# Rows of the model in pairs: another split of the gate and up weights over the partitions

## What was changed

Step k of gate and up no longer takes every eighth row. The 1024 rows are now four blocks of 256, and in block a partition p holds the two rows 256a + 2p and 256a + 2p + 1, which lie as 4 KB in one piece. So a partition reads four runs of 4 KB, each 512 KB after the last, where it read one of 16 KB; what it holds fills the same bytes on chip. The features of the normalised rows are written in the new order, and the router's weights are loaded in it, each of the two tensors in two transfers for every layer.

```diff
--- before.py
+++ after.py
@@ -65,6 +65,8 @@
 TURNS_PLACE = [len(range(place, E, PLACES)) for place in range(PLACES)]
 TURNS_SLOT = [TURNS_MIX + TURNS_PLACE[s // 3] for s in range(RING)]
 UNIT = KD * 512
+
+PAIR = 2
 
 SLOTS = 32
 ROUNDS = S // SLOTS
@@ -483,11 +485,17 @@
             def weights_of(index, i):
 
                 name = ("w_exp_gate", "w_exp_up", "w_exp_down")[i]
-                order = "o (k p) n -> p (o k) n" if i == 2 else "o (p k) n -> p (o k) n"
-                return A[name].rearrange("l e a b -> (l e) a b")[ds(index, 1), :, :].rearrange(order, p=P)
+                rows = A[name].rearrange("l e a b -> (l e) a b")[ds(index, 1), :, :]
+                if i == 2:
+                    return rows.rearrange("o (k p) n -> p (o k) n", p=P)
+                return rows.rearrange("o (a p b) n -> p (o a) (b n)", p=P, b=PAIR)
+
+            def by_row(tile):
+
+                return tile.rearrange("p (a b) n -> p a (b n)", b=PAIR)
 
             def late_home(i):
-                return late_down if i == 2 else late_gu[:, i, :, :]
+                return late_down if i == 2 else by_row(late_gu[:, i, :, :])
 
             def expert(l, e, i):
 
@@ -495,7 +503,7 @@
                     sp.dma_start(late_home(i), weights_of(l * E + e, i)).then_inc(late_in[i], 16)
                 else:
                     s = 3 * (e % PLACES) + i
-                    sp.dma_start(kw(s) if i == 2 else kn(s), weights_of(l * E + e, i)).then_inc(slot_in[s], 16)
+                    sp.dma_start(kw(s) if i == 2 else by_row(kn(s)), weights_of(l * E + e, i)).then_inc(slot_in[s], 16)
 
             cols = [C_DV, C_DQ, C_DK, C_WQ] + [C_GATE + 512 * i for i in range(4)]
 
@@ -615,10 +623,11 @@
                 pool.sem_inc(pool_marks, 1)
                 pool.dma_start(bias_t[:, :, :], bass.AP(scratch, 0, [[1, P], [2 * S, HEADS], [1, SPAN]])).then_inc(bias_in, 16)
 
-                pool.dma_start(w_r[:, l:l + 1, :, 0:GROUPS], A["w_router_group"][l:l + 1, :, :].rearrange(
-                    "o (p k) n -> p o k n", p=P)).then_inc(router_in, 16)
-                pool.dma_start(w_r[:, l:l + 1, :, RG:RW], A["w_router_expert"][l:l + 1, :, :].rearrange(
-                    "o (p k) n -> p o k n", p=P)).then_inc(router_in, 16)
+                for lo, hi, name in ((0, GROUPS, "w_router_group"), (RG, RW, "w_router_expert")):
+                    home = w_r[:, l:l + 1, :, lo:hi].rearrange("p o (a b) n -> p (o a) b n", b=PAIR)
+                    rows = A[name][l:l + 1, :, :].rearrange("o (a p b) n -> p (o a) b n", p=P, b=PAIR)
+                    for i in range(PAIR):
+                        pool.dma_start(home[:, :, i, :], rows[:, :, i, :]).then_inc(router_in, 16)
 
                 pool.dma_start(sub_row, A["diff_subln"][l:l + 1, :].broadcast_to((P, P))).then_inc(sub_in, 16)
 
@@ -869,7 +878,7 @@
                         for k in range(OUT_HELD, KD):
                             m = wout(k, t, half)
                         m.then_inc(wout_done, 1)
-                pe.wait_ge(router_in, l * 32 + 16 * 3)
+                pe.wait_ge(router_in, 16 * (2 * PAIR * (l + 1) + 1))
                 pe.wait_ge(router_pad, 2)
                 router(0, range(KD // 2))
                 transposes(l, 1, 1)
@@ -1452,8 +1461,9 @@
                     merge_lo(j)
 
                 dve.wait_ge(gain_ffn_in, l * 16 + 16)
-                def by_feature(a, order, half):
-                    return a.rearrange("q " + order + " -> q p k", k=KD)[:, half * (P // 2):(half + 1) * (P // 2), :]
+                def by_row_of(a, order, half):
+                    v = a.rearrange("q (" + order + ") -> q a b p", p=P, b=PAIR)
+                    return v[:, half * (KD // PAIR // 2):(half + 1) * (KD // PAIR // 2), :, :]
                 for t in range(TT):
                     for half in range(2):
                         n = 2 * t + half + 1
@@ -1461,8 +1471,8 @@
                         c = slice(half * 512, half * 512 + 512)
                         dve.scalar_tensor_tensor(x[:, t, c], (psS, psT)[t][:, half, :], 0.5, x[:, t, c], ALU.mult, ALU.add).then_inc(x_added, 1)
                         dve.wait_ge(x_added, l * ADDS_LAYER + (X_LOADED + n))
-                        m = dve.tensor_tensor(by_feature(h[:, t, :], "(k p)", half), by_feature(x[:, t, :], "(p k)", half),
-                                              by_feature(gain_ffn[:, :], "(p k)", half), ALU.mult)
+                        m = dve.tensor_tensor(by_row_of(h[:, t, :], "a b p", half), by_row_of(x[:, t, :], "a p b", half),
+                                              by_row_of(gain_ffn[:, :], "a p b", half), ALU.mult)
                     m.then_inc(h_ready, 1)
                     if t == 0:
                         copy_hT(l, 0)
```

## What the kernel has to compute

```
for l in range(2):
    x = x + merged_attention(rms_norm(x, norm_mix[l])) @ w_out[l]
    t = rms_norm(x, norm_ffn[l])                    # 256 x 1024
    g_logits = t @ w_router_group[l] + b_rg         # 1024 x 4
    e_logits = t @ w_router_expert[l] + b_re        # 1024 x 32
    # top-1 group, then top-2 experts of that group, softmax weights
    for e in range(32):                             # tokens routed to e
        hid = silu(t_e @ w_gate[l, e]) * (t_e @ w_up[l, e])   # 1024 x 512 each
        y_e = hid @ w_down[l, e]                    # 512 x 1024
    x = x + weighted sum of the y_e
out = rms_norm(x, norm_final)
```

## Where the time went without the edit

| what | value |
|---|---|
| time, median of 3 | 1378.73 us (1378.1 to 1378.85) |
| the profiled execution | 1380.99 us, span 1379.1 us |
| TensorE matmul, busy | 975.1 us (71%) |
| TensorE weight load, busy | 683.4 us (50%) |
| VectorE, ScalarE, busy | 427.4 us (31%), 332.9 us (24%) |
| mean granted TensorE clock | 0.882 |
| read from memory | 470.91 MB |
| chain that ended last | DMA 46%, PE 29%, queue of SyncE 11%, DVE 8%, ACT 5% |
| packets | 81151 in all, 64414 of them under 8 KB |
| gate into ring | 44 issues of 2048 KB, 34.4 us to landing (median) |
| up into ring | 44 issues of 2048 KB, 30.8 us to landing |
| down into ring | 44 issues of 2048 KB, 34.5 us to landing |

### Profiler output for the unedited kernel

One profiled execution on the slowest core, in us unless ns is written; L12 is line 12 of the kernel. 1 busy time (PEld: TensorE's weight loads), 2 busy tenths in 40 slices (PEclk: granted clock), 3 DMA queues, 4 the chain that ended last, 5 costly groups with the idle time before them and its releaser, 6 DMA issues.

```text
span 1379.1 us, 21837 instructions
## 1 busy us (share of the span) xinstructions
PE 975.1 (71%) x9653; PEld 683.4 (50%) x9653; DVE 427.4 (31%) x845; ACT 332.9 (24%) x758; POOL 11.5 (1%) x24
## 2 busy tenths in 40 slices
PE   5988997755666655466599889786665566655556
PEld 4987885432433423233498788643342333333223
DVE  4577663211112111101356767521111111111111
ACT  4457532110101101010345763311010101101002
POOL 2000000000000000000000000000000000000000
PEclk9999998987789889888899999898888888899885
DMA  9943366999999999999993354599999999999991
GB/s 300 374 170 122 139 260 271 424 422 417 423 421 420 420 424 419 420 422 419 381 317 123 123 197 185 222 422 418 421 423 420 420 422 420 418 424 420 419 404 44
DMA packets 81151, 473.45 MB, mean 343 GB/s; under 512 B 3985, under 2 KB 6126, under 8 KB 64414
## 3 DMA queue, kind: packets, MB, share of 16 engines
q1 hardware_dynamic: 79472, 466.45, 83.3%
q0 software_dynamic: 1488, 5.48, 1.4%
q10 hardware_dynamic: 94, 0.07, 0.0%
HBM read 470.91 MB, written 1.07 MB: 342 GB/s over the span
## 4 chain that ended last, share of the span: by engine, by line
DMA 46%; PE 29%; SPq 11%; DVE 8%; ACT 5%; issue 1%; DVEq 0%; ACTq 0%
DMA ring<-in_w_exp_up_dram 45%; SPq L498 11%; PE psT L754 8%; PE psA L666 2%; PE psA L667 2%; PE psA L668 2%; ACT h L1024 2%; ACT gate_hi_r L1074 1%; DVE ring_r L1389 1%; PE psA L834 1%; PE psA L835 1%; PE psA L836 1%; PE psS L896 1%; DVE h L1334 1%; DVE h L1303 1%
## 5 line engine op out<-in xcount | busy, mean ns | idle before, releaser
L1597 DVE TENSOR_TENSOR late<-moe,psT 128x128 f32<-128x128 f32 x64 | 18.4, 288 | 539.4 <-ACT moe L1200 539.4
L754 PE MATMUL psT<-ring,late 128*32 128x256 f32 x1408 | 112.8, 490 | 98.9 <-DMA ring<-in_w_exp_up_dram 98.9
L754 PE MATMUL psT<-ring,hT 128*32 128x256 f32 x1408 | 100.9, 450 | 78.5 <-DMA ring<-in_w_exp_up_dram 77.3
L1200 ACT ACTIVATE moe<-psT 128x128 f32<-128x128 f32 x64 | 17.8, 278 | 538.5 <-PE psT L754 538.5
L754 PEld LDWEIGHTS psT<-ring,late 128*32 128x32 f32 x1408 | 62.4, 140 | 148.3 <-issue 137.1
L668 PE MATMUL psA<-hT_hi_r,ring_r 128*128 128x256 f32 x448 | 126.8, 283 | 0.0
L754 PEld LDWEIGHTS psT<-ring,hT 128*32 128x32 f32 x1408 | 57.7, 129 | 119.3 <-issue 102.4
L1602 DVE COPY hT<-psT 32x256 f32<-32x256 f32 x128 | 54.3, 424 | 163.3 <-PE psT L762 162.4
L762 PE MATMUL psT<-ring,late 128*32 128x256 f32 x1408 | 85.1, 382 | 16.5 <-ACT late L1202 16.5
L754 PE MATMUL psT<-late 128*32 128x256 f32 x640 | 52.4, 499 | 49.7 <-DMA late<-in_w_exp_up_dram 49.7
L668 PEld LDWEIGHTS psA<-hT_hi_r,ring_r 128*128 128x128 f32 x448 | 86.1, 192 | 0.0
(11 more groups left out here) (303 smaller groups left out, 1586.3 us busy)
## 6 DMA issues: line engine op xcount, KB each, us to landing
ring<-in_w_exp_gate_dram SPq DMA_DIRECT2D x44, 2048.0 KB, 34.4
ring<-in_w_exp_up_dram SPq DMA_DIRECT2D x44, 2048.0 KB, 30.8
ring<-in_w_exp_down_dram SPq DMA_DIRECT2D x44, 2048.0 KB, 34.5
late<-in_w_exp_up_dram SPq DMA_DIRECT2D x21, 2048.0 KB, 30.6
late<-in_w_exp_gate_dram SPq DMA_DIRECT2D x21, 2048.0 KB, 34.2
late<-in_w_exp_down_dram SPq DMA_DIRECT2D x21, 2048.0 KB, 34.4
ring<-in_w_in_dram SPq DMA_DIRECT2D x16, 2048.0 KB, 21.8
ring<-in_w_out_dram SPq DMA_DIRECT2D x4, 2048.0 KB, 8.0
```

The source lines that it names most:

```text
L754: m = pe.matmul(psT[SLOTS * g:SLOTS * (g + 1), b, 0:2 * P], x_cols(k), gu[:, :, k, g * P:(g + 1) * P], start=(k == 0), stop=(k == KD - 1))
L1200: act.activation(sg[:, :], psT[:, e % 2, 0:P], ACT.Silu).then_inc(sg_ready, 1)
L1597: dve.tensor_tensor(hid[:, :], sg[:, :], psT[:, e % 2, P:2 * P], ALU.mult).then_inc(hid_ready, 1)
```

## A guess before measuring

The prediction took weight transfers to bound both expert stages. Shorter gate and up packets would add 22 us as read, or 36 us with blur removed, other terms about nothing, giving 1407 us, range 1388 to 1422.

## Timing with the edit

Slower: a run takes 1.7% more time than it did.

| | before | after |
|---|---|---|
| time, median | 1378.79 us (1378.1 to 1379.52, 4 runs) | 1402.16 us (1399.73 to 1402.95, 4 runs) |
| ratio | | 1.0166, 95% interval 1.0149 to 1.0184 |
| profiled execution, its span | 1380.99 us, 1379.1 us | 1402.95 us, 1401.0 us |
| chain that ended last, DMA | 46% | 48% |
| VectorE multiplication of the normalised rows, one | 1.08 us | 0.69 us |

The kernel is slower by 23.4 us. The page of the changed kernel has these lines on its transfers: rate in 40 slices, packets, and the issues with their size and the median time to landing.

The account below looks back on a forecast made before the run.

Parts of the forecast that it names:

- What bounds the kernel: Both expert stages: weight transfers bind, DMA engines busy all the time at 421 GB/s, one expert every 15 us.
- The price of a packet: Expert stages: down's 4 KB packets moved 409 and 411 GB/s, gate and up's 16 KB packets 427 and 423.
- a queue which still holds several units leaves no gap: Weight transfer queue: issues may block earlier with more packets queued, but no gap in the transfers follows; no time added.
- The sum: Gate and up transfers, 575 us of 862 us in the expert stages: slower packets add 22 to 36 us.
- The upper end: Gate and up transfers: with the windows' blur taken out, 428 GB/s falling to 403 adds 6%, 36 us.
- The reordered multiplication: Multiplication of the normalised rows, eight instructions of 1.08 us: worth a microsecond at most either way.
- The way to be not slower: Expert stages: rate differences are a window artefact, 427 GB/s throughout, about 1369 us; faster by over 0.2% given 0.12.

## Review

### Why the prediction was right

The change was forecast to be slower, 1407 us in a range of 1388 to 1422; it measured 1402.16 us, 23.4 us or 1.66% above the 1378.79 us of before (interval 1.49% to 1.84%). **The main cause is a fixed cost of each packet, in a kernel whose two expert stages are as long as their transfers take: with gate and up cut into 4 KB packets the rate there fell from 421 to 409 GB/s, and the two stages grew by 26.4 us.**

- **What bounds the kernel.** The step said that the weight transfers set the pace of both expert stages. It held: the stages grew from 439.2 and 439.3 us to 452.5 and 452.4 us, 3.0%, and 421 divided by 409 is 1.029. With gate and up in 8 KB runs the rate was 417 GB/s and the stages 443.5 and 443.7 us; with all expert weights in 16 KB runs (and hidden values that met other rows of down) it was 427 GB/s and they were 433.2 and 433.0 us. In each case the stage's length times its rate is the same to within 0.1%.

- **The price of a packet, read from the kernel before.** The step took the down weights, already in 4 KB packets, as the proxy, and read 409 and 411 GB/s in their windows against 427 and 423 in those of gate and up. As a proxy it held: all in 4 KB moves 409 GB/s, all in 16 KB 427. That two windows of five microseconds gave the number so closely is in part luck. In the same trace of before, three such windows that end where TensorE's products of gate and up begin read 400, 401 and 395 GB/s:

```profile
415.00:420.20 5.20, 2.80 (x28) 2.59 (x27) 1.58 (x5) 0.87 (x2) 0.00 (x0) 1.00 0.97 400
...
430.00:435.00 5.00, 0.00 (x0) 0.00 (x0) 0.00 (x0) 0.00 (x0) 0.00 (x0) 0.73 0.97 401
...
445.00:450.00 5.00, 1.78 (x32) 0.78 (x24) 0.94 (x3) 0.75 (x2) 0.00 (x0) 0.94 0.95 395
```

  Placed as the prediction placed them, 2.2 us ahead of the products, the 27 windows of the second stage average 417 GB/s and lie between 397 and 427. Placed 5 us ahead they average 405, with 428 in the ten microseconds behind each. So the sign and the rough size of the gap were in the trace, and its exact size was not. As time of one engine for one packet, with 16 engines, that is 160 ns for 4 KB (16 x 4096 B / 409 GB/s) and 614 ns for 16 KB. A line through the two has a fixed part of 9 ns, and puts gate and up in 8 KB with down in 4 KB at 417 GB/s, as measured, and the 2 KB rows of the projections at 387, where the windows from 40 to 60 us of the seven kernels showed 384 to 387. Cutting a packet of 16 KB into four thus adds 27 ns to 614. Whether the fixed part arises in the transfer engine or in the memory that it reads is not told apart by these runs; it counts as busy time of the engines (share 1.03). The Trainium skill, "DMA: Bandwidth & Descriptors", section "iDMA fabric — 4 AXI ports for 8 engines, asymmetric across TPBs", states 408.7 GB/s for one stream of loads with 4 KiB rows, in transfers of 1 MiB; by that, the trace agrees with its 409.

- **It is the length and not the addresses or the queue.** The prediction gave the change the proxy's rate because the run length, the source order and the destination agreed, without telling which of them matters. With the old rows and places, and only each 16 KB piece sent as four of 4 KB, the kernel took 1406.61 us at 410 GB/s. With the packets of before and at most four units of 2 MB under way, it took 1379.14 us at 421 GB/s, against 1379.79 us for the kernel before beside it. So the packets' length alone brings the loss, and the shallower queue none of it. The step that a queue which still holds several units leaves no gap held too.

- **The sum.** It had two ends, 22 us from the windows as read and 36 us from an estimate that took the windows' blur out (428 GB/s falling to 403), over 575 us of gate and up. The upper end was the mis-sized term: 4 KB packets moved 409 GB/s and not 403. Its own numbers spoke against it: two thirds of the bytes at 428 and one third at 403 make 419 GB/s together, where the trace of before had 421; 427 and 409 make 421. With 427 falling to 409 the same sum gives 575 x 0.044, or 25.3 us, and 26.4 us were measured in the stages. Putting the forecast between the ends made it 5 us too high.

- **What was set aside as small.** The reordered multiplication was put at a microsecond at most either way. One went from 1.08 to 0.69 us, 3.1 us of VectorE's time for all eight. The stretches ahead of the first stage and between the two are shorter by 0.6 and 1.4 us, but with at most four units under way and the old multiplication they were shorter by 0.7 and 1.0 us as well, so nothing beyond a microsecond is shown to come from it. The 2.5 us saved behind the last products were not foreseen: eight products at the very end took 4.32 us against 6.62, at a granted clock of 0.88 against 0.54. Why the clock stood higher there is open.

- **The way to be not slower.** This rival said that the two rates were an artefact of short windows and that all transfers would then move at 427 GB/s, for a time of 1369 us (the rates over 862 us make it 1367). It did not occur: over 400 us, from 240 to 640, the changed kernel moved 409 GB/s and the one before 421.

### What to carry to other kernels

Where one kernel moves two tensors with different run lengths through a busy queue, short windows of its trace hint at the rate of each, and give a first price of a change of the run length before it is made. Single windows of five microseconds spread from 397 to 427 GB/s here for one kind of transfer, so many have to be averaged, and the pair of rates has to add up to the rate of the whole stage. In a stage that waits for transfers alone, fixed packet costs still count at several KB: 4 KB in place of 16 KB for two thirds of the bytes cost 3.0% of the stage, 8 KB cost 1.0%. A longer run must be paid for where the data are used: with the down weights too in 16 KB runs, and the columns of gate and up read with a step of four to suit, the rate rose to 427 GB/s and the time stayed, 1380.15 us against 1379.79. The slower products took back some 6.3 us at the ends of each stage, which is all that the rate had gained.

### What the runs showed of the hardware that had not been expected

- How long an issue holds SyncE went with the length of the packets. With all expert weights in 16 KB packets an issue took 0.33 to 0.44 us (930 to 990 us) and a unit landed 31.5 to 39.4 us later. With 4 KB packets most issues were held for 4.9 to 5.1 us and landing came 24 us after their start, so that about 19 us of transfers, somewhat under four units of 512 packets, were under way. In the mixture of before the issues of gate were held for 8 to 10 us; with the same mixture and at most four units under way, an issue took 0.33 to 0.38 us. That the limit is one on packets is an inference from these numbers; it was not tried alone.

- A matmul whose moving operand (the one streamed through TensorE, here the weights, 256 columns of float32) is read with a step of four elements took 632 ns at the full granted clock, against 379 ns with neighbouring columns. TensorE's busy time in the window from 918 to 963 us rose from 31.57 to 42.47 us with it, and the granted clock there was 1.00 where it had been 0.85. The strided matmul did not follow the clock: it took the same 632 ns from 1350 to 1357 us, where the granted clock was 0.65. The Trainium skill, "SBUF — State Buffer", section "Door 1: The DMA port swizzle", states that an access which crosses to a new line of 16 bytes pays a penalty, and that full bandwidth takes at least two hits on each line. A step of four float32 hits each line once, and by that the trace agrees, with 632 ns against 379. The same section puts the step that costs nothing at four float32; read as this step, the trace differs from it. No run here tried a smaller step.

- Four issues of 512 KB in place of one of 2 MB cost no rate beside the other kernel with 4 KB packets: 409 GB/s in both from 240 to 640 us, with the engines of the transfers at a share of 1.03.
